# The w_up product with its wide and narrow matmuls grouped in fours

## The edit

Within one contraction tile, the four matmuls with `w_hi` are issued together and the four with `w_lo` together, in place of alternating them for each `j`. On the last contraction tile the `w_lo` group comes first. Operands, PSUM ranges, start and stop flags and the signal at the end stay as they are.

```diff
                 for i in range(KH):
                     t = KH * k + i
-                    for j in range(4):
-                        w = slice(P * j, P * j + P)
-
-                        def by_lo():
-                            return pe.matmul(ps[:, q0 + j, 0:S], w_lo[:, s, i, w], xT[:, t, 0, :], start=False,
-                                             stop=False)
-
-                        if t == KT - 1:
-                            by_lo()
-                        last = pe.matmul(ps[:, q0 + j, :], w_hi[:, s, i, w],
+
+                    def by_hi(j):
+                        return pe.matmul(ps[:, q0 + j, :], w_hi[:, s, i, P * j:P * j + P],
                                          xT[:, t, :, :].rearrange("p a c -> p (a c)"), start=t == 0, stop=t == KT - 1)
-                        if t != KT - 1:
-                            last = by_lo()
+
+                    def by_lo(j):
+                        return pe.matmul(ps[:, q0 + j, 0:S], w_lo[:, s, i, P * j:P * j + P], xT[:, t, 0, :],
+                                         start=False, stop=False)
+
+                    for part in (by_lo, by_hi) if t == KT - 1 else (by_hi, by_lo):
+                        for j in range(4):
+                            last = part(j)
                 last.then_inc(w_used, 1)
```

## The computation

```python
hn = rms_norm(x, norm_mlp[l])                                  # (256, 2048)
x = x + jnp.square(jax.nn.relu(hn @ w_up[l])) @ w_down[l]      # w_up (2048, 8192), w_down (8192, 2048)
```

## Baseline

| | before |
|---|---|
| time, median of 3 runs (range) | 1386.83 us (1386.8 to 1387.33) |
| the profiled execution, its span | 1385.3 us |
| granted TensorE clock, mean | 1.000 of full speed |
| TensorE busy | 1378.8 us (100%) |
| VectorE / ScalarE busy | 739.6 us (53%) / 625.2 us (45%) |
| DMA | 258.73 MB, mean 187 GB/s |

### One profiled run, no edit

One profiled execution on the slowest core, in us unless ns is written; L12 is line 12 of the kernel. 1 busy time (PEld: TensorE's weight loads), 2 busy tenths in 40 slices (PEclk: granted clock), 3 DMA queues, 4 the chain that ended last, 5 costly groups with the idle time before them and its releaser, 6 DMA issues.

```text
span 1385.3 us, 17331 instructions
## 1 busy us (share of the span) xinstructions
PE 1378.8 (100%) x6683; PEld 1157.2 (84%) x6683; DVE 739.6 (53%) x738; ACT 625.2 (45%) x713; POOL 19.9 (1%) x34
## 2 busy tenths in 40 slices
PE   9999999999999999999999999999999999999999
PEld 7888888888888888888888888888888888888887
DVE  5566555444654555555565656444445656554443
ACT  5545455455444444444454444333334444443332
POOL 1111000000000000000000000000000000000000
PEclk9999999999999999999999999999999999999999
DMA  8555555544656555555555555555565555555552
GB/s 276 189 191 184 182 166 168 167 152 152 236 194 205 185 184 193 199 182 182 183 186 186 189 192 188 183 199 195 187 198 190 185 182 182 184 203 190 187 206 92
DMA packets 132549, 258.73 MB, mean 187 GB/s; under 512 B 6250, under 2 KB 8340, under 8 KB 132244
## 3 DMA queue, kind: packets, MB, share of 16 engines
q1 hardware_dynamic: 130336, 257.97, 56.3%
q10 hardware_dynamic: 2164, 0.09, 0.1%
HBM read 255.94 MB, written 2.10 MB: 186 GB/s over the span
## 4 chain that ended last, share of the span: by engine, by line
PE 99%; DMA 0%; DVE 0%; ACT 0%; issue 0%; SPq 0%; ACTq 0%
PE ps L853 23%; PE ps L855 23%; PE ps L854 23%; PE ps L876 17%; PE ps L871 9%; PE ps L885 2%; DMA rows<-in_x_dram 0%; PE ps L905 0%; PE ps L953 0%; PE ps L1010 0%; PE ps L997 0%; PE ps L998 0%; PE ps L984 0%; PE ps L996 0%; PE ps L972 0%; PE ps L973 0%
## 5 line engine op out<-in xcount | busy, mean ns | idle before, releaser
L588 DVE TENSOR_TENSOR w_lo<-raw,w_hi 128x1024 fp32r<-128x1024 f32 x480 | 587.6, 1225 | 605.3 <-ACT w_hi L359 604.1
L359 ACT ACTIVATE w_hi<-raw 128x1024 fp32r<-128x1024 f32 x480 | 509.7, 1062 | 724.2 <-PE ps L855 527.0
L876 PE MATMUL ps<-xT,w_hi 128*128 128x512 f32 x1024 | 360.1, 398 | 0.0
L871 PE MATMUL ps<-xT,w_lo 128*128 128x256 f32 x1024 | 284.8, 281 | 0.0
L853 PE MATMUL ps<-w_hi,xT 128*128 128x512 f32 x640 | 254.9, 398 | 0.7 <-DVE w_lo L588 0.7
L855 PE MATMUL ps<-w_hi,xT 128*128 128x512 f32 x640 | 249.7, 390 | 0.0
L854 PE MATMUL ps<-w_lo,xT 128*128 128x512 f32 x640 | 249.2, 389 | 0.0
L876 PEld LDWEIGHTS ps<-xT,w_hi 128*128 128x128 f32 x1024 | 191.4, 188 | 45.8
L871 PEld LDWEIGHTS ps<-xT,w_lo 128*128 128x128 f32 x1024 | 193.3, 189 | 1.5
L853 PE MATMUL ps<-w_hi,merged 128*128 128x512 f32 x384 | 149.8, 390 | 0.0
L853 PE MATMUL ps<-w_hi,branch 128*128 128x512 f32 x384 | 149.5, 389 | 0.0
(11 more groups left out here) (174 smaller groups left out, 593.9 us busy)
## 6 DMA issues: line engine op xcount, KB each, us to landing
raw<-in_w_in_dram SPq DMA_DIRECT2D x79, 1024.0 KB, 5.0
raw<-in_w_up_dram SPq DMA_DIRECT2D x64, 1024.0 KB, 5.4
raw<-in_w_down_dram SPq DMA_DIRECT2D x64, 1024.0 KB, 5.0
raw<-in_w_out_dram SPq DMA_DIRECT2D x16, 1024.0 KB, 5.0
raw<-in_w_branch_b_dram SPq DMA_DIRECT2D x8, 1024.0 KB, 4.9
raw<-in_w_branch_a_dram SPq DMA_DIRECT2D x8, 1024.0 KB, 5.1
rows<-in_x_dram SPq DMA_DIRECT2D x8, 256.0 KB, 8.5
rows<-in_x_dram SPq DMA_DIRECT2D x1, 2048.0 KB, 8.0
```

The source lines that it names most:

```text
L359: act.activation(w_hi[:, k % RING, :, :], raw[:, k // 2, KH * (k % 2):KH * (k % 2) + KH, :], ACT.Copy).then_inc(hi_made, 1)
L588: dve.tensor_tensor(w_lo[:, k % RING, :, :], raw[:, k // 2, KH * (k % 2):KH * (k % 2) + KH, :], w_hi[:, k % RING, :, :].bitcast(F32), ALU. ...
L871: return pe.matmul(ps[:, q0 + j, 0:S], w_lo[:, s, i, w], xT[:, t, 0, :], start=False, stop=False)
L876: last = pe.matmul(ps[:, q0 + j, :], w_hi[:, s, i, w], xT[:, t, :, :].rearrange("p a c -> p (a c)"), start=t == 0, stop=t == KT - 1)
```

## Measured

The edit hardly moved the run time (-0.13%).

| | before | after |
|---|---|---|
| time, median (range), 20 runs each | 1386.91 us (1386.61 to 1388.96) | 1385.18 us (1384.83 to 1387.08) |
| ratio to before, 95% interval | | 0.9987 (0.9981 to 0.9993) |
| granted TensorE clock, mean | 1.000 | 1.000 |
| one block of w_up, most blocks | 22.593 us | 22.440 us |

The change takes 1.7 us off, 0.13%. The forecast was 4.6 us. A block is one of the 16 groups of 512 columns of w_up, timed from its first matmul to the first of the next.

A forecast was written before the change was run, and what follows sets the result against it. The prediction took TensorE to bound the whole kernel. A w_up tile was to fall from 1412 to 1394 ns, 18 ns less times 256 tiles, 4.6 us off 1386.91 us: forecast 1382.3 us, range 1377.5 to 1387.8.

The forecast's parts named there:

- TensorE bounds the product: Whole kernel: TensorE busy 100% of the span, 99% of the chain of waits; in w_up it waits for nobody.
- all of the gain is on the path: w_up product: the 4.6 us saved all count, since ScalarE and VectorE are about half idle and feed the ring in time.
- the order alone moves the time, through who follows whom: w_up tile: all matmuls, loads, waits and signals stay; four wide-to-narrow steps become one, three wide-to-wide and three narrow-to-narrow appear.
- a wide matmul behind a wide one takes 226 ns: w_up tile after: three wide-to-wide steps at 226 ns each, from 0.46 us for two wide ones less the usual 0.234.
- the forecast 1394: w_up tile after, in ns: 3 x 226 + 234 + 3 x 121 + 119, against 1412 before.
- the usual 234: w_up product: 234 ns from a wide matmul to the narrow one behind it, from its 17.3% of the chain.
- every tile before costs the average, 1412 ns: w_up product before: each tile is four pairs of 353 ns, priced from chain shares over all 1,024 pairs.
- The way to slower: w_up narrow runs: weight loads hide only under narrow matmuls; steps at 130 ns would give about 1389 us; slower by over 0.2%: 0.11.
- The chances: Whole kernel time: faster by over 0.2% 0.62, within 0.2% 0.27, slower by over 0.2% 0.11.

## Review

### Why the prediction was right in direction, and its gain more than twice the measured one

**The main cause.** The w_up product is 16 blocks of 16 tiles, and a tile is four pairs of a wide matmul (512 columns) and a narrow one (256). It runs in two halves of eight blocks, with other work between them. In the kernel before, alternating 512-wide and 256-wide matmuls ran with an excess in 14 of the 16 blocks: 353 ns a pair, where the two widths by themselves take 226.7 + 120.0 = 347 ns. Grouping them in fours makes the excess smaller there, 1403 ns a tile in place of 1413. It does not remove it, as a wide matmul behind a wide one still takes 232 to 235 ns, and so the gain is small. Over 14 blocks that is 2.1 us; the one block that had no excess before got 0.24 us slower and the first 0.07, which leaves 1.8 us by the trace and 1.7 us measured (1386.91 to 1385.18 us).

**That TensorE bounds the product, and that all of the gain is on the path**: right. TensorE carries 99% of the chain before and after, and the sum over blocks comes out as the time.

**That the order alone moves the time, through who follows whom**: right that the order moves it, wrong that the neighbour sets the price. With 512 columns everywhere in the product each step was 226.7 ns, with 256 everywhere 120.0 ns, and only the mixture had more. But a step had no fixed price: the same pair, wide then narrow, took 353 ns in most blocks and 347 in one, and the wide steps inside one run of wide matmuls read from 236 down to 227 ns.

**That a wide matmul behind a wide one takes 226 ns**: this is the step that failed. It measured 234.4, 234.6 and 231.8 ns at the three places of a run of four. Three times 226 was forecast, so 23 ns too little a tile; the other steps were 14 ns too dear in the forecast (the last wide one 228 in place of 234, the narrow ones 117 to 120 in place of 119 to 121), which leaves the tile 9 ns above the forecast 1394, or 2.3 us over 256 tiles. The 226 came from a piece of 0.46 us for two wide matmuls at a block edge, the one place where the kernel before has them in a row, less the usual 234 for the second. The start times of the trace show the split the other way round, 231 and 224: the step behind such a place is not the usual one. And its agreement with the 227 ns of the other weight products (`half_rows`) proved nothing, since they have no narrow matmuls. With eight wide ones in a row the steps read 234, 236, 228, 232, 231, 227, 227, 227: a run of four ends before the pace of a uniform stream is reached.

**That every tile before costs the average, 1412 ns**: this hid the rest. The forecast gain was 0.29 us a block. Fourteen blocks gained 0.15 each, which leaves 1.9 us missing, and the first two, where the old order ran partly or wholly without the excess, lost 0.07 and 0.24, which leaves 0.9 more. The chain's share over the whole product mixed 14 blocks with the excess, one that ran free and one that did so in part, so the forecast could not see that the old order can run at 1387 ns a tile, better than the 1403 of the grouped order. With the order of the last tile of a block made like the others, the alternating kernel took 1384.8 us, as fast as the grouped one within the noise, with seven blocks of 22.19 us in its first half and eight of 22.6 in its second.

**The way to slower, narrow matmuls in a row settling at 130 ns for want of time for their weight loads**: it did not happen. They settled at 120.0 ns, and when the whole product was made of 256-wide matmuls the kernel took 1394.5 us, where 3,072 x 120 ns gives 1394.1.

**The chances**: 0.62 was put on faster by over 0.2%; the change fell within 0.2%, which had 0.27. The time lies inside the range of 1377.5 to 1387.8 us, but so did the 1386.8 us of no change at all, so this says little for the steps.

**What was ruled out.** A succession of wide and narrow on the same PSUM bank was one suspect: with the narrow ones sent to a bank two away, the kernel took 1387.0 us and its steps were unchanged. The weight load under a short matmul was another: with 384 columns in place of 256 the excess should have gone, and it was 6.7 ns a pair in two blocks and 13.4 in the other fourteen; and with 256 columns everywhere each step took 120.0 ns. A higher price of wide accumulating matmuls fell too: they took 226.7 ns with no narrow ones about.

**What stays open.** What the state is. It depends on what the stream did before: eight transposes ahead of each block brought 12 blocks of 16 to 1387 ns a tile and left four at 1413. No record shows what TensorE waits for in those 6 ns a pair, and whether the grouped order has a free state of its own was not tried; it did not find one behind the eight transposes of its first block, where its tiles took 1400 to 1406 ns as everywhere.

### What to carry to other kernels

Where TensorE issues matmuls of different widths one after another, compare the pair with the sum of the two widths in uniform streams: here 353 against 347 ns. Equal widths in long runs come nearer to that sum (1413, 1403 and 1397 ns a tile for runs of one, four and eight), but an alternation whose order is never reversed can reach it as well (22.19 us a block in one half, 22.6 in the other). Read the time of each block, not the average of the product, before pricing a step: one block of sixteen at 22.20 in place of 22.59 us said that the order was not all. Where one code runs at two rates, a mean over both is the price of neither. A step taken from the edge of a block is not a price for the middle of a run.

### What the runs showed of the hardware

- A stream of 128x128 weight loads and 512-wide matmuls settled at 226.7 ns a matmul, of 256-wide ones at 120.0 ns, at a granted clock of 1.00. The Trainium skill, "TensorE: Matmul & The Clock Gate", section "Wait — 56ns, not 53.3ns?", states 215.7 ns start to start for 512 columns at full clock. The 226.7 measured here, with a weight load for each matmul, is 11 ns above it; for this kernel the measured step decides.
- For the three widths tried, the settled step lies on one line: 120.0 ns at 256 columns, 173.3 at 384 and 226.7 at 512. That is 0.417 ns a column, which agrees with the granted clock (its 2.4 GHz level), and 13.3 ns a matmul that do not depend on the width.
- The same alternating instructions ran at 347 or at 353 ns a pair in one execution, in a pattern that repeats to a nanosecond or so: 233, 117, 241, 120, 236, 113 ns with the excess, 230 and 117 in the second block, without it. The pattern of blocks was the same when the PSUM banks were changed.
- The excess of an alternating pair was none or 6.6 ns with a narrower matmul of 256 columns, 6.7 or 13.4 ns with one of 384, and none where both had 512. At 256 columns eight transposes of 128 columns ahead of the stream brought the lower value in 12 blocks of 16; at 384 the lower value held up to the first reversal of order.
